# Modulation tiles of a second layer's gate move from one stage to the next, with their rows placed between convolution and pooling steps

**Profiler page.** One profiled execution on the slowest core, in us unless ns is written; L12 is line 12 of the kernel. 1 busy time (PEld: TensorE's weight loads), 2 busy tenths in 40 slices (PEclk: granted clock), 3 DMA queues, 4 the chain that ended last, 5 costly groups with the idle time before them and its releaser, 6 DMA issues.

```text
span 2998.6 us, 48547 instructions
## 1 busy us (share of the span) xinstructions
PE 2857.1 (95%) x17809; PEld 2474.9 (83%) x17809; DVE 1784.0 (59%) x3201; ACT 1452.6 (48%) x2227; POOL 1827.7 (61%) x756
## 2 busy tenths in 40 slices
PE   6899999999899799999988999999999999999999
PEld 4688886777778798878877888999987888888888
DVE  2487982799788857548679998772325444442000
ACT  3222222566422532258645787665446555555443
POOL 1244443333333674455665777668787888888998
PEclk9899999999999899999988999999999999999999
DMA  9877321565687797233674444345565766665655
GB/s 400 318 266 271 142 98 68 201 209 187 230 307 289 250 360 283 84 121 119 229 290 134 158 165 152 136 146 176 168 203 174 246 230 232 239 215 191 208 205 188
DMA packets 147414, 621.50 MB, mean 207 GB/s; under 512 B 16288, under 2 KB 17616, under 8 KB 126288
## 3 DMA queue, kind: packets, MB, share of 16 engines
q1 hardware_dynamic: 146128, 614.48, 57.5%
q10 hardware_dynamic: 1152, 5.24, 0.4%
HBM read 617.54 MB, written 2.12 MB: 207 GB/s over the span
## 4 chain that ended last, share of the span: by engine, by line
issue 46%; POOL 29%; PE 24%; POOLq 1%; DVE 0%; DVEq 0%
POOL w_low L690 29%; PE bank L725 16%; PE bank L726 8%; POOLq L685 0%; POOLq L689 0%; POOLq L690 0%; DVE region L1825 0%; DVE region L1828 0%; DVEq L1825 0%; POOLq L2658 0%
## 5 line engine op out<-in xcount | busy, mean ns | idle before, releaser
L690 POOL TENSOR_TENSOR w_low<-raw,w_high 128x1024 fp32r<-128x1024 f32 x752 | 1827.5, 2448 | 1159.9 <-ACT w_high L1197 1156.8
L1197 ACT ACTIVATE w_high<-raw 128x1024 fp32r<-128x1024 f32 x752 | 793.0, 1057 | 794.9 <-PE bank L738 294.4
L736 PE MATMUL bank<-h,w_high 128*128 128x256 f32 (+1 forms) x2816 | 949.8, 337 | 15.6 <-POOL w_low L690 12.5
L737 PE MATMUL bank<-h,w_high 128*128 128x256 f32 (+1 forms) x2816 | 935.9, 332 | 0.0
L738 PE MATMUL bank<-h,w_low 128*128 128x256 f32 (+1 forms) x2816 | 935.6, 332 | 0.0
L736 PEld LDWEIGHTS bank<-h,w_high 128*128 128x128 f32 x2816 | 538.0, 191 | 92.7 <-issue 25.0
L725 PE MATMUL bank<-h,w_high 128*128 128x512 f32 x1664 | 583.9, 395 | 8.4 <-DVE h L1791 4.2
L738 PEld LDWEIGHTS bank<-h,w_low 128*128 128x128 f32 x2816 | 537.7, 191 | 51.0
L737 PEld LDWEIGHTS bank<-h,w_high 128*128 128x128 f32 x2816 | 538.3, 191 | 50.1 <-issue 0.7
L726 PE MATMUL bank<-h,w_low 128*128 128x256 f32 x1664 | 467.8, 281 | 0.0
L725 PEld LDWEIGHTS bank<-h,w_high 128*128 128x128 f32 x1664 | 313.5, 188 | 80.6 <-POOL w_low L690 4.6
(11 more groups left out here) (256 smaller groups left out, 3506.8 us busy)
## 6 DMA issues: line engine op xcount, KB each, us to landing
raw<-in_w_in SPq DMA_DIRECT2D x344, 512.0 KB, 3.6
raw<-in_w_up SPq DMA_DIRECT2D x176, 512.0 KB, 3.5
region<-in_w_rows SPq DMA_DIRECT2D x71, 1024.0 KB, 7.4
row_extra<-in_w_rows SPq DMA_DIRECT2D x57, 1024.0 KB, 6.9
raw<-in_w_out SPq DMA_DIRECT2D x96, 512.0 KB, 5.6
raw<-in_w_down SPq DMA_DIRECT2D x96, 512.0 KB, 3.4
row_extra<-in_w_half_rows SPq DMA_DIRECT2D x64, 512.0 KB, 4.3
region<-in_w_mods SPq DMA_DIRECT2D x28, 1024.0 KB, 9.6
```

The costliest lines, as they stand in the source:

```text
L690: nc.gpsimd.tensor_tensor(WL[s][:, part], RAW[s][:, part], WH[s][:, part], ALU.subtract) \
L736: nc.tensor.matmul(bank[:, 0:n], WH[slot][:, w], h, start=first and j == 0, stop=False)
L737: nc.tensor.matmul(bank[:, 0:n], WH[slot][:, w], l, start=False, stop=False)
L1197: return nc.scalar.activation(out, in_, func, **kw)
```

**Timings so far.**

| | before |
|---|---|
| median of 3 runs | 3005.51 us (2998.6 to 3023.86) |
| the profiled execution's own time | 3000.39 us |
| its span in the profile | 2998.6 us |
| TensorE matmuls, busy | 2857.1 us (95%) |
| VectorE, busy | 1784.0 us (59%) |
| ScalarE, busy | 1452.6 us (48%) |
| GpSimd, busy | 1827.7 us (61%) |
| DMA, mean over the span | 207 GB/s |
| granted TensorE clock, mean | 0.979 |

**Computes.**

```python
for l in range(DEPTH):                          # DEPTH = 2, D_MODEL = 2048
    shift, scale, gate = jnp.split((s_lat @ w_mod[l] + b_mod[l])[:, None, :], 3, axis=-1)
    shift_c, scale_c, gate_c = jnp.split(s_ctx @ w_mod[l] + b_mod[l], 3, axis=-1)
    hx = _rmsnorm(x, norm_g[l]) * (1.0 + scale) + shift
    hc = _rmsnorm(ctx, norm_g[l]) * (1.0 + scale_c) + shift_c
    q, k, v, g_att, u_pool, g_pool, a_conv, b_conv, g_conv = jnp.split(hx @ w_in[l], SPLITS, axis=-1)
    ...
    y_pool = _multiscale_pool(u_pool, w_pool, pool_scale)           # windows 2, 4, 8, 16
    y_conv = _conformer_conv(a_conv, b_conv, w_dw, b_dw, ...)       # 31 taps, then a layer norm
    y = jnp.concatenate([y_att * jax.nn.silu(g_att), ...], axis=-1)
    x = x + gate * (y @ w_out)
```

**Change tried.** The second layer's gate (16 tiles) is computed in a new row stage `gate1` behind the rows of `in1` instead of in `out0`. `out0` goes from 36 row steps to 20; `in1` and `gate1` together have 52 where `in1` had 33. Rows of `in1` are now two halves of 1024 elements, so that the conditioning vector takes two PSUM banks. Rows 18 to 32 stand in the convolution, one after every second turn, 33 ahead of the pooling, 34 to 38 after every third pooling turn, and 39 to 51 behind it. Both the convolution's and the pooling's sums use banks 4 and 7, so TensorE's sum over the convolution also waits for the pooling, and its pooling product waits for the gate.

```diff
-    ROW_STAGES = {"in0": (ROW_IN0, 34), "att0": (ROW_ATT0, 64), "out0": (ROW_OUT0, 36), "in1": (ROW_IN1, 33), ...}
+    ROW_GATE1 = [ROW_EXTRA[:], *r2(10240)]
+    ROW_STAGES = {"in0": (ROW_IN0, 34), "att0": (ROW_ATT0, 64), "out0": (ROW_OUT0, 20), "in1": (ROW_IN1, 34), "gate1": (ROW_GATE1, 18), ...}
-    out0_rows = lambda n: min(36, 4 + 9 * (n + 1) // 4)
+    out0_rows = lambda n: min(20, 2 + 5 * (n + 1) // 4)
...
         def row_in1(e):
-            if e == 0:
-                row_cond("in1", e, slice(2, 3))
+            if e >= 34:
+                if e % 9 == 7:
+                    row_cond("gate1", e - 34, slice(0, 1), (e - 34) // 9, 2)
+                else:
+                    row_load("gate1", e - 34, dram["w_rows"][64 + 8 * ((e - 34) // 9) + (e - 34) % 9 - 1])
+            elif e % 17 == 0:
+                row_cond("in1", e, slice(2, 3), e // 17, 2)
             else:
-                row_load("in1", e, dram["w_rows"][32 + e - 1])
+                row_load("in1", e, dram["w_rows"][32 + 16 * (e // 17) + e % 17 - 1])
...
-                    begin, plan = 4, [3 + 3 * max(0, t - 4) // 4 + 7 * max(0, t - 19) // 4 for t in range(28)]
-                    n_rows, row = 33, row_in1
+                    begin, plan = 4, [3 + max(0, t - 4) + 5 * max(0, t - 19) // 2 for t in range(36)]
+                    n_rows, row = 52, row_in1
...
         def conv_sum(l):
             pe.wait_ge(sem("cv_conv"), l + 1)
+            if l:
+                pe.wait_ge(sem("cv_pool"), l + 1)
...
         def pool_product(l):
             pe.wait_ge(sem("cv_pool"), l + 1)
+            if l:
+                pe.wait_ge(sem("row_out"), ROW_DONE["gate1"])
...
-        def small(l):
+        def small(l, rows=None):
-            pools = in_banks(1, 2) if l else [y[:, 0, :], *AUX[1:]]
+            pools = in_banks(0, 3) if l else [y[:, 0, :], *AUX[1:]]
...
+                if rows and turn % 2:
+                    rows(18 + turn // 2)
...
+            if rows:
+                rows(33)
...
+                if rows and turn % 3 == 2:
+                    rows(34 + turn // 3)
...
             last.then_inc(sem("cv_pool"), 1)
+            for e in range(39, 52) if rows else ():
+                rows(e)
...
         def rows_in1(e):
-            place = row_landed("in1", e)
-            row_sum(mod_col(95 + e, 2), place, place, 4, UNIT).then_inc(sem("row_used"), 1)
+            gate = e >= 34
+            stage, e = ("gate1", e - 34) if gate else ("in1", e)
+            units, tile0, cond = (8, 80, 0) if gate else (16, 96, 2)
+            half, unit = e // (units + 1), e % (units + 1) - 1
+            if unit < 0:
+                row_vector(stage, e, 5, HALF, 0 if gate else H_AT["in1"] + KT)
+                return
+            place = row_landed(stage, e)
+            for r in range(2):
+                m = 2 * unit + r
+                weights = place[:, HALF * r:HALF * (r + 1)]
+                last = row_sum(mod_col(tile0 + m, cond) if half else ROW_PART[:, 32 * gate + m:32 * gate + m + 1],
+                               weights, weights, 5, HALF)
+            last.then_inc(sem("row_used"), 1)
...
-                for e in range(9, 33):
+                for e in range(9, 18):
                     rows_in1(e)
-                small(1)
+                small(1, rows_in1)
             attention(l)
-            dve.wait_ge(sem("row_out"), ROW_DONE[("in0", "in1")[l]])
+            dve.wait_ge(sem("row_out"), ROW_DONE[("in0", "gate1")[l]])
...
-                for e in range(4):
+                for e in range(2):
                     rows_out0(e)
```

More of the change, by code:

```diff
@@ L96, in lay_out @@
     out["w_mods"] = mods[:32]
-    early, late = np.concatenate([mods[32:48], mods[64:80]]), np.concatenate([mods[48:64], mods[80:96]])
-    out["w_rows"] = np.concatenate([rows_of(early, 0, 2), rows_of(early, 1, 2), rows_of(mods[96:128]),
+    early = np.concatenate([mods[32:48], mods[64:80]])
+    out["w_rows"] = np.concatenate([rows_of(early, 0, 2), rows_of(early, 1, 2),
+                                    rows_of(mods[96:128], 0, 2), rows_of(mods[96:128], 1, 2),
+                                    rows_of(mods[80:96], 0, 2), rows_of(mods[80:96], 1, 2),
                                     rows_of(mods[128:144], 0, 2), rows_of(mods[128:144], 1, 2),
                                     rows_of(mods[176:192], 0, 2), rows_of(mods[176:192], 1, 2),
-                                    *(rows_of(late, q, 4) for q in range(4))])
+                                    *(rows_of(mods[48:64], q, 4) for q in range(4))])
     rows = rows_of(mods[144:176])
@@ L341, in build @@
     ROW_IN1 = [ROW_EXTRA[:], *r2(4096, 6144)]
+    ROW_GATE1 = [ROW_EXTRA[:], *r2(10240)]
     ROW_OUT1 = [ROW_EXTRA[:], *r2(0, 4096)]
     ROW_UP = [ROW_EXTRA[:]]
-    ROW_STAGES = {"in0": (ROW_IN0, 34), "att0": (ROW_ATT0, 64), "out0": (ROW_OUT0, 36), "in1": (ROW_IN1, 33), "out1": (ROW_OUT1, 18), "up": (ROW_UP, 18)}
+    ROW_STAGES = {"in0": (ROW_IN0, 34), "att0": (ROW_ATT0, 64), "out0": (ROW_OUT0, 20), "in1": (ROW_IN1, 34), "gate1": (ROW_GATE1, 18), "out1": (ROW_OUT1, 18), "up": (ROW_UP, 18)}
     ROW_FIRST, ROW_LANDED = {}, {}
@@ L529, in row_out0 @@
                 sp.wait_ge(sem("at_y"), 8)
-            if e % 9 == 0:
-                row_cond("out0", e, slice(0, 2), e // 9, 4)
+            if e % 5 == 0:
+                row_cond("out0", e, slice(0, 2), e // 5, 4)
             else:
-                row_load("out0", e, dram["w_rows"][96 + 8 * (e // 9) + e % 9 - 1])
+                row_load("out0", e, dram["w_rows"][112 + 4 * (e // 5) + e % 5 - 1])
         def row_in1(e):
-            if e == 0:
-                row_cond("in1", e, slice(2, 3))
+            if e >= 34:
[5 more added lines that the diff above has]
+                row_cond("in1", e, slice(2, 3), e // 17, 2)
             else:
-                row_load("in1", e, dram["w_rows"][32 + e - 1])
+                row_load("in1", e, dram["w_rows"][32 + 16 * (e // 17) + e % 17 - 1])
         def row_out1(e):
@@ L546, in row_out1 @@
             else:
-                row_load("out1", e, dram["w_rows"][64 + 8 * (e // 9) + e % 9 - 1])
+                row_load("out1", e, dram["w_rows"][80 + 8 * (e // 9) + e % 9 - 1])
         def row_up(e):
@@ L553, in row_up @@
             else:
-                row_load("up", e, dram["w_rows"][80 + 8 * (e // 9) + e % 9 - 1])
+                row_load("up", e, dram["w_rows"][96 + 8 * (e // 9) + e % 9 - 1])
         row_in0(0)
@@ L601, in stream @@
                 assert asked == n_rows
-                with sp.Fori(len(plan) // 2, 18) as i:
-                    two(i)
+                if l == 0:
+                    with sp.Fori(len(plan) // 2, 18) as i:
+                        two(i)
                 unit(9, 0)
@@ L624, in stream @@
                 for t in range(4, 17):
-                    plan = out0_rows(t - 4) + 1 if t < 16 else 36
+                    plan = out0_rows(t - 4) + 1 if t < 16 else 20
                     for e in range(asked, plan):
@@ L1890, in small @@
                 own.mark(V.tensor_copy(pools[g], up[:, g, :]))
-            for off in [o_ for h in range(8) for o_ in (-1 - h, h + 1)][:15]:
+            if rows:
+                rows(33)
+            for turn, off in enumerate([o_ for h in range(8) for o_ in (-1 - h, h + 1)][:15]):
                 groups = [g for g in range(4) if -(1 << g) <= off < (1 << g)]
@@ L2007, in rows_out0 @@
         def rows_out0(e):
-            q, unit = e // 9, e % 9 - 1
+            q, unit = e // 5, e % 5 - 1
             if unit < 0:
@@ L2013, in rows_out0 @@
             place = row_landed("out0", e)
-            def total(r, c):
+            weights = [place[:, QUARTER * r:QUARTER * (r + 1)] for r in range(4)]
+            for r, c in ((0, 0), (1, 0), (0, 1), (2, 0), (1, 1), (3, 0), (2, 1), (3, 1)):
                 n = 4 * unit + r
[L2018 to L2034, removed]
+                total = mod_col(48 + n, c) if q == 3 else ROW_PART[:, 32 * q + 2 * n + c:32 * q + 2 * n + c + 1]
@@ L2035, in rows_out0 @@
+                if c:
+                    own.wait(1 if r < 3 else 0)
+                last = row_sum(total, weights[r], weights[r] if c else ROW_OUT[:, QUARTER * (r % 2):QUARTER * (r % 2 + 1)],
+                               6 + c, QUARTER)
+                if c == 0:
+                    own.mark(last)
             last.then_inc(sem("row_used"), 1)
-            if e == 35:
+            if e == 19:
                 dve.wait_ge(sem("row_used"), ROW_ALL["out0"])
-                part = [ROW_PART[:, 48 * i:48 * (i + 1)] for i in range(3)]
+                part = [ROW_PART[:, 32 * i:32 * (i + 1)] for i in range(3)]
@@ L2039, in rows_out0 @@
                 for i in (1, 2):
                     seq(add(part[0], part[0], part[i]))
-                row_bias(ROW_ALL["out0"], 48, 16, 0, 2, 0)
-                row_bias(ROW_ALL["out0"], 80, 16, 0, 1, 32).then_inc(sem("row_out"), 1)
```

(15 more changed lines are left out.)

**Predicted.** TensorE was taken to pace the first output projection, and SyncE's queue, blocked by VectorE's row places, to stall it in the second input projection. 50 less 10 less 5 gives plus 35 on 3005: 3040 us, range 2996 to 3064.

**After the run.** Change in run time: +1.6%.

The changed kernel takes 3060.85 us (median of 4 runs, 3053.68 to 3067.09) where the kernel before takes 3014.69 (median of 4, 2998.6 to 3025.66): the ratio is 1.0157, with a 95% interval of 1.0094 to 1.022. The change made the kernel slower by about 47 us.

The account below looks back on a forecast made before the run.

Parts of the forecast that it names:

- The stall behind unit 20: Second input projection: weights wait behind rows asked for faster than VectorE frees their places; TensorE stalls 50 us.
- Unit 27: Second input projection: this weight unit needs row 42 used, near 1232 us; TensorE wants it about 1181.
- The 5 us taken off "for overlaps": Second input projection and whole sum: some 5 us allowed for overlaps, subtracted from the predicted loss.
- Sixteen loads fewer save nothing in the first output projection but 10 us at its end: First output projection: TensorE sets the pace, so nothing saved there; VectorE's late end after the last tile gives 10 us.
- The sum: Whole kernel: 50 us of stall, less 10, less some 5 for overlaps, is plus 35 us on 3005.
- The way to be not slower: Second input projection: VectorE starts the convolution early enough that the queue never blocks; only 10 us saved remain, 2995 us.

**Why the prediction was right, and what it mis-sized.**

**The main cause.** The changed kernel is slower because SyncE issues rows and weight units in one order, and asks for rows faster than VectorE, now busy with a convolution turn between any two of them, frees their places (three for the rows of `in1`, two for the gate's); the weights stand behind the row that cannot be asked for, and TensorE runs dry for 59.1 us (15 waits from 980 to 1290 us). Asking for the same rows at 2 to 3 a weight unit instead of 3 to 4, with nothing else changed, brought the ratio to the kernel before from 1.0157 to 1.0011 [0.9986, 1.0036]. VectorE's added work and TensorE's two new waits stayed as they were in that kernel, so they are not the main cause.

A part of the waiting does not come from the pace. SyncE waits until every row of `in1` is used before it asks for the gate's first one, so that this row goes out 15.8 us after the row before it (1171.02 and 1186.84 us), where rows inside the convolution go out 5.3 us apart. TensorE's longest wait, 12.4 us, is for the unit behind it. With slower requests the pause is still 15.8 us, and TensorE still waits 4.9 us (2 to 3 rows a unit behind unit 20) or 7.7 us (slowed ahead of unit 20 too) for the unit behind it. What the change would be worth without this pause was not tried.

**The stall behind unit 20** was predicted from the cost of a row and two convolution turns, 5.7 us, against a unit's 10.8 us of matmuls: a row is asked for only when VectorE has freed a place, and the weights behind it wait too. That mechanism held: inside the convolution rows went out 5.3 us apart, 3 to 4 to a unit (the forecast had 2 to 4), and the stall put at 50 us was 46.3 us of TensorE's waits (7 waits from 1120 us on). The convolution was put near 1100 us; its first instruction is at 1099.48. Unit 27 was forecast to be asked for near 1232 us; SyncE asked at 1230.38:

```profile
1230.01 0.33 SPq L512 DMA_DIRECT2D region<-in_w_rows  x1
1230.38 0.91 SPq L467 DMA_DIRECT2D raw<-in_w_in  x2
```

Row and unit are 0.37 us apart, so it is the row's place that sets the unit's time. That the two times are so near is partly luck. The convolution, the pooling and four more rows were put at 85, 35 and 10 us, which from 1100 us makes 1230, and took 82, 32 and 16. And the forecast counted three places for every row: the gate's rows have two, so unit 27 needed row 43 used and not row 42, which cost 1.3 us here, and the 15.8 us at the gate's first row were not foreseen.

**The size of the loss was too small**: 50 us were forecast for the second input projection, 75 measured between its norm and the first score of attention (386.24 against 311.67 us). Two parts were missing. First, the plan asks for a row a unit ahead of unit 20 as well, and TensorE wants a narrow unit every 5.7 us (48 matmuls, at 419 in 50 us before), while VectorE, between parts of the norm of the context, uses a row only about every 7.7:

```profile
1004.26 1.21 DVE L1976 SCALAR_TENSOR_TENSOR region<-region,bank 128x1024 f32<-128x1024 f32 x1
...
1011.50 1.21 DVE L1976 SCALAR_TENSOR_TENSOR region<-region,bank 128x1024 f32<-128x1024 f32 x1
...
1019.73 1.21 DVE L1976 SCALAR_TENSOR_TENSOR row_extra<-row_extra,bank 128x1024 f32<-128x1024 f32 x1
```

That cost 12.8 us of waiting (8 waits of TensorE up to 1120 us); at 3 rows to 4 units, the pace of the kernel before, TensorE was busy 89.60 of the 90 us from 980. Second, the granted clock was lower where TensorE had gaps. Between 1120 and 1280 us 447 matmuls were busy for 113.70 us, 0.254 us each, at a mean granted clock of 0.85; in the kernel with the rows taken out of `out0` and put nowhere, 702 took 159.03 us, 0.227 each, at 1.00. That is about 447 x 0.028 = 12 us, an estimate. In the 20 us from 1120, where TensorE was busy for 9.06 us, the granted clock was 0.66, a mean of stretches at 2.4 and at 1.2 GHz: right behind a wait of 11.10 us the matmuls begin 0.43 us apart (from 1171.23 us), later in the same unit 0.23 us apart (at 1178 us). The Trainium skill, "TensorE: Matmul & The Clock Gate", in the section on what is actually happening, says that the lower rate is the default and that activity releases it; the windows agree. The waits of 59.1 us and these 12 us make 71 of the 75; the rest is open. The 5 us taken off "for overlaps" had no row behind them, and went the wrong way.

**"Sixteen loads fewer save nothing in the first output projection but 10 us at its end": the end held, the "nothing" did not.** Before the change the last residual, at 987.02 us, began 12.2 us behind TensorE's last matmul of the stage; after it, at 969.32, 0.4 us behind. The late square, the last row and its sums all went off its path, and that end gave 11.8 us against the 10 forecast. These are that last matmul before and after:

```profile
974.82 0.39 PE L738 MATMUL bank<-h,w_low 128*128 128x512 f32 x1
```

```profile
968.89 0.39 PE L747 MATMUL bank<-h,w_low 128*128 128x512 f32 x1
```

But this matmul came 5.9 us earlier, although the changed kernel's TensorE began the stage 2.3 us later (792.21 against 789.94 us): 8.2 us more, which the prediction had put at nothing because TensorE was full from 900 to 950 us. The stage's start, which it did not look at, had the same blocked queue. SyncE's timeline of the kernel before has the fifth unit of `out0` behind rows until 833.52 us:

```profile
833.15 0.33 SPq L509 DMA_DIRECT2D row_extra<-in_w_rows  x1
833.52 0.91 SPq L464 DMA_DIRECT2D raw<-in_w_out  x2
```

and TensorE waits for its weights, its only wait from 800 to 975 us:

```profile
PE bank L736 <- POOL w_low L690: 6.5, 1, 6.5
```

In the changed kernel the unit goes out at 815.99 us and that wait is gone. From 840 to 860 us, behind it, the granted clock was 0.85 before and is 1.00 now. With the rows taken out of this stage alone, and the gate's product left out, the kernel took 2989.09 us, a ratio of 0.9897 [0.9868, 0.9926], against the 10 us forecast. By the traces the stage gave 20 us (11.8 and 8.2; the first score of the next attention also came 20 us earlier in that kernel); the ratio says 22 to 40 us. What makes the difference is open. The fastest runs of the two kernels are 19 us apart (2978.99 and 2997.89), the slowest 25 (2995.84 and 3021.2), so the two rates described in the last section may be mixed differently in the two; that is not shown.

**The sum.** That the sum came out near is partly luck: the loss was 1.5 times and the gain twice what was forecast (75 against 50 us, 20 against 10), and the two errors took each other away in part. Plus 35 us was predicted and about plus 47 measured; 3060.85 us is within the range, 3 us below its upper end. By the traces it is 75 less 20, 55 us.

**The way to be not slower** that was named, a convolution early enough that the queue never blocks, did not come about: the convolution began when forecast, and the queue blocked. What helped was a slower order of requests. It only brought the kernel back to even: with rows asked for more slowly both ahead of unit 20 and behind it (3011.06 us, ratio 0.9999 [0.9974, 1.0025]), TensorE still waited 11.0 us for weights and 3.8 us for the sum behind the convolution's mean, and the stage was 20 us longer than before (331.48 against 311.67 us from its norm to the first score), which is what the other stage had gained.

**What to carry to other kernels.**

Where one queue issues both the stream that feeds the bottleneck and a side stream with few buffers, compare the pace at which the side stream is asked for with the pace at which its consumer really frees buffers, instructions in between included; if it is faster, the main stream stops. Here, moving side work into an engine's idle time cost 1.6% until the order of requests was slowed to that engine's new pace, and then came to even. Look at the point where one group of buffers is handed over to the next, too: a wait for the whole first group is longer than a wait for one buffer. Look for such waits in the stage that the work leaves, too: there the same cost can come back as a gain, as the 8.2 us did here.

**What the runs showed that was not expected.**

Late in the program, where none of the kernels differ, executions ran at two rates with the granted clock at 1.00. Windows of the up projection, of the kernel before, the changed one, and the one with rows slowed behind unit 20:

```profile
2440.00:2540.00 100.00, 100.00 (x579) 88.19 (x578) 42.80 (x90) 58.42 (x91) 85.78 (x37) 1.00 0.66 226
```

```profile
2440.00:2540.00 100.00, 100.00 (x568) 86.67 (x568) 41.16 (x87) 57.23 (x89) 84.20 (x37) 1.00 0.67 233
```

```profile
2440.00:2540.00 100.00, 100.00 (x579) 87.51 (x578) 42.74 (x89) 58.35 (x91) 85.47 (x37) 1.00 0.65 230
```

579 or 568 matmuls in 100 us, 1.9% apart, with identical instructions. The stretch from the last norm (2254.5 us before, 2308.2 after) to the end takes 744 us before and 757 after; the other three have 744 (rows slowed behind unit 20), 757 (slowed throughout) and 758 (`out0` alone). So the first two drift 13 us further apart there, and their spans, 2998.6 and 3065.3 us, overstate the change by that much; marks inside the stages do not. Why the rates differ is not known.
